# Unit tiles of an expert layer: the high and rest products of the activations joined into one 512-column product, their two halves added on VectorE

## The chip, the cores and the metric

The kernel runs on one core of a Trainium2 chip. A core has TensorE (PE, matrix products into the PSUM banks), VectorE (DVE), ScalarE (ACT) and GpSimd (POOL), each with its own instruction stream, and SyncE (SP), whose queue issues the transfers here. Engines wait for one another by semaphores. The metric is the device time of one execution in microseconds (us).

## The reference, cut to what matters

Two transformer-like blocks follow one another, on 256 tokens of width 1024, in float32. The first ends in a layer that picks, for every token, 128 of 16384 one-neuron experts; the changed part is its dense form, in which all experts are computed for all tokens and a gate matrix, zero for those not picked, selects:

```
experts = e_a * PEER_N_KEYS + e_b
gw = jax.nn.softmax(sc, axis=-1)
...
u = u_tab[eb]
act = jax.nn.gelu(jnp.einsum('td,tkd->tk', xb, u).astype(jnp.float32), approximate=False)
wts = (gb * act).astype(v_tab.dtype)
return jnp.einsum('tk,tkd->td', wts, v_tab[eb])
```

`u_tab` and `v_tab` have 16384 rows of 1024; each is streamed once, in 128 tiles of 128 experts.

## The kernel before, in words

**Split products.** A float32 product is made of three: every weight tile w is split into `w_hi` (rounded) and `w_lo` (the rest), every activation likewise, and hi·hi + hi·lo + lo·hi are summed in a PSUM bank. For a weight tile ACT writes `w_hi` (`split_high`, 128x1024), then DVE or POOL writes `w_lo` (`split_rest`). There are two buffers of each, so tile e+2 can be split only when PE has used tile e. `split_high(e)` waits for `hi_used`; `split_rest(e)` waits for `hi_ready` and for `hi_begun`, that is until PE has begun tile e-1. Weights come through a ring of four tiles, which SP fills (`fetch`), each when the `w_lo` of the tile four before is written.

**Unit tiles** (`units`, by way of `split_channels`). For each of 128 tiles of `u_tab`, PE makes 24 products of 256 columns into one bank: for each of 8 slices of the width, the weight slice stands in the array and the activations `a3_hi`, then `a3_lo`, stream past (16 products), and then `w_lo` with `a3_hi` (8 products). ACT takes the bank through Gelu into one of four slots `UNITS` (`unit_out`), and SP stores the slot to DRAM (`store_units`). Banks 4 and 5 alternate.

The 128 tiles lie in three stages. In the first (`u1`, 52 tiles) DVE first searches the best keys of every token (`best_keys`, `best_pairs`, `gate_scores`), while POOL makes the `w_lo`; ACT then takes the exponentials of the gates, and `gates` on DVE makes them a softmax. In the second (`u2`, 64 tiles, 16 turns of four) DVE makes the `w_lo` (`split_rest`), and after each tile PE makes four small products of one-hot matrices (`w`), which build the gate matrix `WT` for four tokens: DVE writes `ROWHOT` (four instructions) and, for three tiles of four, `COLUMN` (one); for the fourth, ACT writes `COLUMN` (`columns`). ACT empties the bank of each `w` (`dense`). The third stage (`u3`, 12 tiles) has units alone.

Then come 128 tiles of `v_tab` (`values`): a unit is loaded back to `UNITS_IN`, DVE multiplies it by its gate row and splits it into `gated_hi` and `gated_lo` (`gate_row`), and PE makes 12 products of 512 columns.

The order of the work on each engine is the order of the program text. Line numbers in rows are those of helpers: L962 is every matrix product, L1782 every ACT operation, L2471 `split_rest` on DVE, L870 on POOL, L2985 `ROWHOT`, L2990 `COLUMN`, L2942 to L2944 `gates`.

Of the kernel before, what the change touches and what calls it, by code (L numbers as in the profile page):

```python
# [135 lines left out]
UD = U0 + 52  # L136
U_EARLY, U_EXP, U_GATED = 52, 48, 64
U_LATE = P - U_EARLY - U_GATED
# [323 lines left out]
def build(nc, A):  # L462
    B = plan_banks()
    with ExitStack() as ctx:
# [11 lines left out]
        def sem(name):  # L476
# [50 lines left out]
        column_onehots = sb("column_onehots", [P, 2, 4, P])  # L527
        gated_hi = over("gated_high", "column_onehots", 0, [P, 4, T])
        gated_lo = over("gated_rest", "scratch", 0, [P, 4, T])
# [17 lines left out]
            y_ready mem_v merged_ready cl_ready cprob gate_sc gate_exp idx_ready onehot_ready  # L547
            p_ready silu_c ctx_abs ctx_l ctx_nk ctx_f ctx_k ctx_kd rope_arg rope_sin g_abs g_e g_l g_nk g_logf
            g_k g_kd g_H z_made dve_columns ctx_e o_root v_ms v_root rows_used v_ready
            oc_ready gdiag x3_ready ffn_center ffn_gelu x4_ready out_ready act_step dve_step zeros_ready half_added  # L550
# [66 lines left out]
        def filled(ins, name):  # L617
            ins.then_inc(bank_full[B.at[name][0]], 1)
# [150 lines left out]
        UNITS = small[:, :].rearrange("p (s t) -> p s t", s=4)  # L769
        UNITS_IN = scratch[:, 1024:2048].rearrange("p (s t) -> p s t", s=4)  # L770
        GATED = slots
# [188 lines left out]
        def _(pe):  # L960
# [68 lines left out]
            def split_channels(e, job, hi, lo_, turn, n, rest_ready, rest_count, part=0, parts=1, half=None):  # L1029
# [416 lines left out]
            with pe.Fori(0, T // 16) as i:  # L1446
                for u in range(4):
                    units(U_EARLY + u, ("u2", u), i)
                    pe.wait_ge(S["onehot_ready"], i * 4 + (u + 1))
                    if u == 0:  # L1450
                        pe.wait_ge(S["column_ready"], i + 1)
                    else:
                        pe.wait_ge(S["dve_columns"], i * 3 + u)
                    b = claim(("w", u), i)
                    for v in range(4):
                        ins = mm(b[:, hsl(v)], COLUMN[:, u % 2, v, :], ROWHOT[:, u % 2, v, :])
                    filled(ins, ("w", u))

            with pe.Fori(0, U_LATE // 4) as i:
                for j in range(4):  # L1460
                    units(U_EARLY + U_GATED + j, ("u3", j), i)

# [315 lines left out]
        def _(act):  # L1778
# [380 lines left out]
            for n in range(16):  # L2159
# [4 lines left out]
                if n in (1, 2):  # L2164
                    ins = func(CLF[:, n - 1, :], CLF[:, n - 1, :], ACT.Exp, scale=-1.0)
                    ins.then_inc(S["ctx_e"], 1)
                if n in (3, 4):
                    act.wait_ge(S["ctx_e"], n - 2)
                    func(CLF[:, n - 3, :], CLF[:, n - 3, :], ACT.Ln, bias=1.0).then_inc(S["ctx_l"], 1)
# [66 lines left out]
            with act.Fori(0, U_LATE // 4) as i:  # L2236
                for j in range(4):
                    act.wait_ge(h_out[j], i * 16 + 16 * (U_EARLY + U_GATED) // 4)
                    unit_out(("u3", j), j, i)
                    split_high(U0 + U_EARLY + U_GATED + j + 2, i, 4)  # L2240

            with act.Fori(0, P // 4 - 1) as i:
# [61 lines left out]
            for m in range(2, N_IN2):  # L2304
# [3 lines left out]
                if m in (16, 18):  # L2308
                    t = (m - 16) // 2
                    act.wait_ge(S["g_abs"], 1)  # L2310
                    func(LF[:, t, :], LF[:, t, :], ACT.Exp, scale=-1.0).then_inc(S["g_e"], 1)
                if m in (19, 20):
                    act.wait_ge(S["g_e"], m - 18)
                    func(LF[:, m - 19, :], LF[:, m - 19, :], ACT.Ln, bias=1.0).then_inc(S["g_l"], 1)
# [114 lines left out]
        def _(dve):  # L2429
# [541 lines left out]
            gate_scores(1)  # L2971
            gates(0)
            gates(1)
# [4 lines left out]
            with dve.Fori(0, T // 16) as i:  # L2978
                for u in range(4):
                    split_rest(UD + u, "lo_ready", i, 4)  # L2980
                    b, n = B.at[("w", (u - 2) % 4)]
                    dve.wait_ge(bank_full[b], i * 2 + (n if u >= 2 else n - 2))
                    for v in range(4):
                        slot = bass.ds(i * 16 + (4 * u + v), 1)
                        ins = ts(ROWHOT[:, u % 2, v, :], C("iota"), slots[:, 0, slot], slots[:, 2, slot],  # L2985
                                 ALU.is_equal, ALU.mult)
                    ins.then_inc(S["onehot_ready"], 1)
                    if u:
                        quad = bc(slots[:, 1, bass.ds(i * 16 + 4 * u, 4)], 2, P)
                        tt(COLUMN[:, u % 2], bc(C("iota"), 1, 4), quad, ALU.is_equal).then_inc(S["dve_columns"], 1)  # L2990
            with dve.Fori(0, U_LATE // 4) as i:
                for j in range(4):
                    split_rest(UD + U_GATED + j, "lo_ready", i, 4)

# [493 lines left out]
```

## Time and profile before

| | |
|---|---|
| Median of 3 runs | 1762.41 us (1762.33 to 1763.24) |
| The profiled execution | 1761.72 us |
| Its span, first to last instruction | 1759.3 us |
| TensorE busy | 1737.6 us (99%), mean granted clock 0.997 |
| TensorE weight loads busy | 1544.7 us (88%) |
| VectorE busy | 1272.6 us (72%) |
| ScalarE busy | 946.4 us (54%) |
| GpSimd busy | 442.4 us (25%) |

Products overlap in the array, so a busy TensorE says that work is always in it, not that it runs at its peak; the pace is read from the starts of the products. The unit tiles run from about 593 to 1024 us of the span, the values up to about 1380.

### The profile page before, as it was taken

The page shows a single profiled execution, that of the slowest core. Times are in us where ns is not written, and L with a number is a line of the kernel's source. Part 1 is how long each engine was busy: PE and PEld are TensorE (multiplying, and loading weights), DVE is VectorE, ACT ScalarE, POOL GpSimd, SP SyncE. Part 2 cuts the span into 40 slices and gives each one's busy share as a digit, 9 for nine tenths or more (in the row PEclk, how much of TensorE's full clock was granted, in tenths as well). Part 3 has the DMA queues.
Part 4 walks back from the last instruction along what each step waited for, and adds up shares of the span by engine and source line. Part 5 has one row for each costly group of instructions (what it writes and reads, how often), then busy time and mean ns, then how long its engine had stood idle before and what let it go on. Part 6 is the DMA issues. An engine that isn't in the chain of part 4 may idle for free.

```text
span 1759.3 us, 33071 instructions
## 1 busy us (share of the span) xinstructions
PE 1737.6 (99%) x11214; PEld 1544.7 (88%) x11214; DVE 1272.6 (72%) x2368; ACT 946.4 (54%) x1397; POOL 442.4 (25%) x209
## 2 busy tenths in 40 slices
PE   9999999999999999999999999999999999999997
PEld 7899987897989999999999988888888778779996
DVE  6777586875536798077777578888888797777777
ACT  5576587544556544577777543333333666344444
POOL 5166753302571488700000000000000000013333
PEclk9999999999999999999999999999999999999999
DMA  6754443577345477765555677677777783455553
GB/s 221 250 169 138 166 165 131 189 244 274 121 167 192 132 227 226 221 177 170 176 179 171 198 262 237 237 238 237 236 236 234 273 272 126 165 179 182 188 182 118
DMA packets 123128, 347.65 MB, mean 198 GB/s; under 512 B 13936, under 2 KB 46832, under 8 KB 122800
## 3 DMA queue, kind: packets, MB, share of 16 engines
q1 hardware_dynamic: 121536, 339.52, 59.4%
q0 software_dynamic: 1520, 7.21, 1.1%
q8 instruction: 41, 0.67, 0.1%
q14 instruction: 31, 0.25, 0.0%
HBM read 328.84 MB, written 17.83 MB: 197 GB/s over the span
## 4 chain that ended last, share of the span: by engine, by line
PE 91%; DMA 2%; DVE 2%; POOL 1%; ACT 1%; issue 1%; DVEq 0%; SPq 0%; POOLq 0%; ACTq 0%
PE banks L962 90%; DMA weight_ring<-in_stream 2%; PE banks L973 2%; POOL weight_rest L870 1%; ACT weight_high L1782 1%; DVE weight_rest L2471 1%; ACT arena L1782 0%; DMA residual<-in_x 0%; ACT scratch L1782 0%; DVE arena L3324 0%; DVE arena L2512 0%; DVE residual L3264 0%; DVE scratch L3279 0%; DVE arena L2511 0%; DVE arena L2650 0%
## 5 line engine op out<-in xcount | busy, mean ns | idle before, releaser
L1782 ACT ACTIVATE weight_high<-weight_ring 128x1024 fp32r<-128x1024 f32 x448 | 472.3, 1055 | 431.6 <-PE banks L962 322.7
L2471 DVE TENSOR_TENSOR weight_rest<-weight_ring,weight_high 128x1024 fp32r<-128x1024 f32 x300 | 368.6, 1230 | 194.9 <-ACT weight_high L1782 189.3
L870 POOL TENSOR_TENSOR weight_rest<-weight_ring,weight_high 128x1024 fp32r<-128x1024 f32 (+1 forms) x148 | 363.5, 2461 | 284.4 <-ACT weight_high L1782 202.4
L962 PE MATMUL banks<-a_high,weight_high 128*128 128x256 f32 x1216 | 304.0, 288 | 0.2 <-ACT weight_high L1782 0.2
L962 PE MATMUL banks<-a_rest,weight_high 128*128 128x256 f32 x1216 | 297.8, 283 | 0.0
L962 PEld LDWEIGHTS banks<-a_high,weight_high 128*128 128x128 f32 x1216 | 232.6, 191 | 1.5 <-issue 1.1
L962 PEld LDWEIGHTS banks<-a_rest,weight_high 128*128 128x128 f32 x1216 | 232.9, 192 | 0.3 <-issue 0.2
L962 PE MATMUL banks<-weight_high,gated_high 128*128 128x512 f32 x512 | 201.2, 393 | 0.0
L962 PE MATMUL banks<-weight_high,gated_rest 128*128 128x512 f32 x512 | 200.2, 391 | 0.0
L1782 ACT ACTIVATE arena<-banks 128x512 f32<-128x512 f32 (+4 forms) x223 | 147.2, 684 | 53.2 <-PE banks L962 38.4
L962 PE MATMUL banks<-a_high,weight_rest 128*128 128x256 f32 x1216 | 170.8, 283 | 1.0 <-POOL weight_rest L870 1.0
L962 PE MATMUL banks<-x_high,weight_high 128*128 128x256 f32 (+1 forms) x680 | 168.6, 286 | 0.1
L962 PE MATMUL banks<-x_rest,weight_high 128*128 128x256 f32 (+1 forms) x680 | 166.5, 283 | 0.0
L962 PEld LDWEIGHTS banks<-a_high,weight_rest 128*128 128x128 f32 x1216 | 156.8, 192 | 1.4 <-POOL weight_rest L870 1.4
L962 PE MATMUL banks<-weight_rest,gated_high 128*128 128x512 f32 x512 | 140.5, 395 | 0.0
L1782 ACT ACTIVATE small<-banks 128x256 f32<-128x256 f32 x128 | 49.0, 383 | 162.6 <-PE banks L962 162.6
L962 PEld LDWEIGHTS banks<-x_high,weight_high 128*128 128x128 f32 x680 | 130.1, 191 | 2.7 <-issue 1.5
L962 PEld LDWEIGHTS banks<-x_rest,weight_high 128*128 128x128 f32 x680 | 130.3, 192 | 1.6 <-issue 0.7
L962 PEld LDWEIGHTS banks<-weight_high,gated_high 128*128 128x128 f32 x512 | 96.1, 188 | 23.4
L962 PEld LDWEIGHTS banks<-weight_high,gated_rest 128*128 128x128 f32 x512 | 96.1, 188 | 21.7
L962 PEld LDWEIGHTS banks<-weight_rest,gated_high 128*128 128x128 f32 x512 | 96.1, 188 | 21.4
L3324 DVE SCALAR_TENSOR_TENSOR arena<-banks,cols,arena 128x189 f32<-128x189 f32 (+2 forms) x176 | 76.0, 432 | 42.6 <-ACT arena L1782 21.9
(365 smaller groups left out, 3100.9 us busy)
## 6 DMA issues: line engine op xcount, KB each, us to landing
weight_ring<-in_stream SPq DMA_DIRECT2D x512, 512.0 KB, 3.5
arena<-in_stream SPq DMA_DIRECT2D x66, 512.0 KB, 4.3
unit_spill<-small SPq DMA_DIRECT2D x128, 128.0 KB, 3.6
scratch<-unit_spill SPq DMA_DIRECT2D x128, 128.0 KB, 3.2
residual<-in_x SPq DMA_DIRECT2D x2, 512.0 KB, 4.1
arena<-in_mem POOLq DMA_DIRECT2D x2, 512.0 KB, 5.4
arena<-in_ctx POOLq DMA_DIRECT2D x2, 512.0 KB, 8.0
arena<-in_keys POOLq DMA_DIRECT2D x1, 1024.0 KB, 5.2
```

The lines of the kernel that those rows point to most:

```text
L870: nc.gpsimd.tensor_tensor(used_columns(e, w_lo[:, e % 2, :]), used_columns(e, raw(e)[0]), used_columns(e, w_hi[:, e % 2, :]), ALU.subtract ...
L962: return nc.tensor.matmul(out, lhsT, rhs, start=start, stop=stop, skip_group_check=True)
L973: ins = nc.tensor.transpose(b[:, k * P:(k + 1) * P], src, ident)
L1782: return nc.scalar.activation(out, in_, f, **kw)
L2471: tt(w_lo[:, e % 2, :], raw(e)[0], w_hi[:, e % 2, :], ALU.subtract).then_inc(S[ready], 1)
L3324: ins = stt(o[:, ro, wo], x[:, ri, wi], tap(k), o[:, ro, wo], ALU.mult, ALU.add)
```

## The change

The activations' two parts now stand in one tensor, `a3_both`, the rest right behind the high part. From tile 37 on (36 in `u1` stay as they were), `split_unit` lets both stream past a weight slice in one product of 512 columns: hi·hi into the first half of a bank, hi·lo into the second. The rest products add to the first half. ACT no longer reads the bank: DVE adds the halves into the slot (`sum_halves`, one `tensor_reduce`) and ACT takes Gelu of the slot in place, which frees the bank. ACT's order turns: `split_high` of the tile after next comes ahead of the Gelu. The gates' exponentials move from behind tile 48 to behind tile 38, `gates` on DVE behind the third sum. `gated_hi` moves from `column_onehots` to `scratch`, `UNITS_IN` the other way. Semaphores `ctx_e` and `g_e` become one, with the same waits, which gives `halves_added`.

```diff
-U_EARLY, U_EXP, U_GATED = 52, 48, 64
+U_EARLY, U_EXP, U_GATED = 52, 36, 64
...
-        a3_hi = over("a3_high", "residual", 0, [P, KC, T])
-        a3_lo = over("a3_rest", "act_feature_major", 0, [P, KC, T])
+        a3_both = over("a3_high_and_rest", "residual", 0, [P, 2, KC, T])
+        assert where["act_feature_major"] == where["residual"] + 4 * KC * T
+        a3_hi, a3_lo = a3_both[:, 0], a3_both[:, 1]
...
-        gated_hi = over("gated_high", "column_onehots", 0, [P, 4, T])
+        gated_hi = over("gated_high", "scratch", 1024, [P, 4, T])
...
+            def split_unit(e, job, turn, rest_ready, rest_count):
+
+                b = claim(job, turn)
+                halves = b.rearrange("p (x t) -> p x t", x=2)
+
+                def high(w):
+                    for k in range(KC):
+                        ins = mm(halves, w[:, hsl(k)], a3_both[:, :, k, :], start=(k == 0), stop=False)
+                        if k == 0:
+                            begun = ins
+                    return begun, ins
+
+                def rest(w):
+                    for k in range(KC):
+                        ins = mm(halves[:, 0, :], w[:, hsl(k)], a3_hi[:, k, :], start=False, stop=(k == KC - 1))
+                    return ins
+
+                filled(split_tile(e, turn, 4, high, rest, rest_ready, rest_count), job)
...
-            with pe.Fori(0, U_EARLY // 4) as i:
+            with pe.Fori(0, U_EXP // 4) as i:
                 for j in range(4):
                     units(j, ("u1", j), i)
+            with pe.Fori(U_EXP // 4, U_EARLY // 4) as i:
+                for j in range(4):
+                    units_by_halves(j, ("u1", j), i)
...
+            def summed_unit_out(a, job, slot, turn=None):
+
+                i_ = 0 if turn is None else turn
+                act.wait_ge(S["halves_added"], i_ * 4 + (a - U_EXP + 1))
+                free(func(UNITS[:, slot, :], UNITS[:, slot, :], ACT.Gelu), job)
...
-            for t in range(TT):
-                act.wait_ge(S["gate_sc"], t + 1)
-                func(EAB[:, t, 2, :], EAB[:, t, 2, :], ACT.Exp).then_inc(S["gate_exp"], 1)
-            for i in range(U_EXP // 4, U_EARLY // 4):
-                for j in range(4):
-                    act.wait_ge(h_out[j], i * 16)
-                    unit_out(("u1", j), j, i)
-                    split_high(U0 + j + 2, i, 4)
+            for a in range(U_EXP, U_EARLY):
+                split_high(U0 + a + 2)
+                summed_unit_out(a, ("u1", a % 4), a % 4)
+                if a == U_EXP + 1:
+                    for t in range(TT):
+                        act.wait_ge(S["gate_sc"], t + 1)
+                        func(EAB[:, t, 2, :], EAB[:, t, 2, :], ACT.Exp).then_inc(S["gate_exp"], 1)
...
             def unit_and_gates(i, u):
 
-                act.wait_ge(h_out[u], i * 16 + 16 * U_EARLY // 4)
-                unit_out(("u2", u), u, i)
                 split_high(U0 + U_EARLY + u + 2, i, 4)
+                summed_unit_out(U_EARLY + u, ("u2", u), u, i)
                 dense(i, u)
...
+            def sum_halves(b, slot):
+
+                V.tensor_reduce(UNITS[:, slot, :], b.rearrange("p (x t) -> p t x", x=2), AX.X,
+                                ALU.add).then_inc(S["halves_added"], 1)
...
+            for a in range(U_EXP, U_EARLY):
+                add_halves(a, ("u1", a % 4), a // 4)
+                if a == U_EXP + 2:
+                    gates(0)
+                    gates(1)
...
+            with dve.Fori(1, T // 16) as i:
                 for u in range(4):
...
+                    sum_halves(ps[:, b, :], (u - 2) % 4)
+                    rest_and_onehots(i, u)
...
             gate_row(0)
+            add_halves(P - 2, ("u3", 2), U_LATE // 4 - 1)
             gate_row(1)
-            for a in range(4):
+            split_rest(V0, "lo_ready")
+            add_halves(P - 1, ("u3", 3), U_LATE // 4 - 1)
+            gate_row(2)
+            for a in range(1, 4):
```

`units_by_halves` is `units` with `split_unit`, and serves `u2` and `u3` as well.

PE, the second tile of a turn of `u2`, before (`a_high` and `a_rest` are the two parts of the activations; 16 products, the first two shown, alternate):

```order
L962 MATMUL banks<-a_high,weight_high 128x256 [waits hi_ready]
L962 MATMUL banks<-a_rest,weight_high 128x256
...
L962 MATMUL banks<-a_high,weight_rest 128x256 [waits lo_ready]
L962 MATMUL banks<-a_high,weight_rest 128x256 x7
```

and the same tile now:

```order
L996 REGISTER_ALU [waits bank_free5]
L963 MATMUL banks<-a_high_and_rest,weight_high 128x512 [waits hi_ready]
L963 MATMUL banks<-a_high_and_rest,weight_high 128x512 x7
L963 MATMUL banks<-a_high_and_rest,weight_rest 128x256 [waits lo_ready]
L963 MATMUL banks<-a_high_and_rest,weight_rest 128x256 x7
```

Sixteen products of 256 columns have become eight of 512, with half as many loads of `w_hi` slices; the eight of the rest stay.

DVE, one tile of `u2` (the third of a turn), before:

```order
L2471 TENSOR_TENSOR weight_rest<-weight_ring,weight_high 128x1024 [waits hi_begun,hi_ready]
L2985 ISA [waits bank_full6]
L2985 TENSOR_SCALAR scratch<-const,expert_slots 128x128
L2990 TENSOR_TENSOR column_onehots<-const,expert_slots 128x512
```

and the same tile now (the one-hot instruction comes four times in both):

```order
L3043 REGISTER_ALU [waits bank_full4]
L3006 TENSOR_REDUCE small<-banks 128x256 [waits units_stored0]
L2503 TENSOR_TENSOR weight_rest<-weight_ring,weight_high 128x1024 [waits hi_begun,hi_ready]
L3028 ISA [waits bank_full6]
L3028 TENSOR_SCALAR scratch<-const,expert_slots 128x128
L3033 TENSOR_TENSOR column_onehots<-const,expert_slots 128x512
```

A sum of the tile two before now stands ahead of `split_rest` in every tile.

ACT, the fourth tile of a turn of `u2`, before (`small` holds the slots, `arena` the gate matrix):

```order
L1782 ACTIVATE small<-banks 128x256 [waits bank_full5,units_stored3]
L1830 REGISTER_ALU [waits ring_loaded1]
L1835 REGISTER_ALU [waits hi_used]
L1782 ACTIVATE weight_high<-weight_ring 128x1024 [waits lo_ready]
L1782 ISA [waits bank_full7]
L1782 ACTIVATE arena<-banks 128x4x128
```

and now:

```order
L1859 REGISTER_ALU [waits ring_loaded1]
L1864 REGISTER_ALU [waits hi_used]
L1811 ACTIVATE weight_high<-weight_ring 128x1024 [waits lo_ready]
L1811 ACTIVATE small<-small 128x256 [waits halves_added]
L1811 ISA [waits bank_full7]
L1811 ACTIVATE arena<-banks 128x4x128
```

The Gelu went behind `split_high`, and waits for DVE's sum where it waited for PE's bank.

## Rows read from the trace of the kernel before

**Rows 1.** The chain that ended last: start us, us, what.
```profile
610.38 119.31 PE banks L962 x992
745.73 634.79 PE banks L962 x3912
```

**Rows 2.** PE timeline in `u1`: start us, us, engine, line, operation, operands.
```profile
706.47 0.28 PE L962 MATMUL banks<-a_high,weight_high 128*128 128x256 f32 x1
706.59 0.28 PE L962 MATMUL banks<-a_rest,weight_high 128*128 128x256 f32 x1
...
708.39 1.12 PE L962 MATMUL banks<-a_high,weight_rest 128*128 128x256 f32 x8
709.35 0.28 PE L962 MATMUL banks<-a_high,weight_high 128*128 128x256 f32 x1
```

**Rows 3.** PE timeline in `u2`: a tile's start and the next.
```profile
903.22 0.36 PE L962 MATMUL banks<-a_high,weight_high 128*128 128x256 f32 x1
...
906.17 1.05 PE L962 MATMUL banks<-scratch,column_onehots 128*128 128x128 f32 x8
906.98 0.36 PE L962 MATMUL banks<-a_high,weight_high 128*128 128x256 f32 x1
```

**Rows 4.** PE timeline, 512-column tiles in the first projection.
```profile
42.03 0.39 PE L962 MATMUL banks<-weight_high,x_high 128*128 128x512 f32 x1
...
43.84 1.07 PE L962 MATMUL banks<-weight_rest,x_high 128*128 128x512 f32 x4
44.75 0.32 PE L962 MATMUL banks<-weight_high,x_high 128*128 128x356 f32 x1
```

**Rows 5.** PE timeline, a 512-column tile of the values.
```profile
1032.67 0.40 PE L962 MATMUL banks<-weight_high,gated_high 128*128 128x512 f32 x1
...
1034.51 1.10 PE L962 MATMUL banks<-weight_rest,gated_high 128*128 128x512 f32 x4
1035.45 0.40 PE L962 MATMUL banks<-weight_high,gated_high 128*128 128x512 f32 x1
```

**Rows 6.** Stretches of `u1`, `u2`, `u3`: busy us (count) by engine, clock, DMA share, GB/s.
```profile
612.00:727.00 115.00, 115.00 (x961) 115.00 (x960) 84.15 (x279) 53.04 (x81) 96.27 (x41) 1.00 0.79 228
750.00:988.00 238.00, 238.00 (x2028) 238.00 (x2027) 171.84 (x364) 173.16 (x269) 0.00 (x0) 1.00 0.59 176
994.00:1022.00 28.00, 28.00 (x236) 28.00 (x235) 12.89 (x12) 12.51 (x21) 0.00 (x0) 1.00 0.79 241
```

**Rows 7.** DVE reductions by shape: count, busy us, mean ns, idle before.
```profile
L2932 DVE TENSOR_REDUCE arena<-arena 128x128 f32<-128x2048 f32 x4 | 9.1, 2286 | 0.1
L2860 DVE TENSOR_REDUCE softmax_stats<-banks 128x2 f32<-128x512 f32 x4 | 2.7, 690 | 0.4 <-PE banks L962 0.4
L2942 DVE TENSOR_REDUCE arena<-arena 128x8 f32<-128x128 f32 x2 | 0.6, 279 | 38.4 <-ACT arena L1782 38.4
L2697 DVE TENSOR_REDUCE small<-const 128x8 f32<-128x128 f32 x1 | 0.4, 390 | 0.0
```

**Rows 8.** ACT and DVE timelines, one tile of `u2`: ACT's `split_high`, then DVE.
```profile
752.49 1.05 ACT L1782 ACTIVATE weight_high<-weight_ring 128x1024 fp32r<-128x1024 f32 x1
...
753.57 1.23 DVE L2471 TENSOR_TENSOR weight_rest<-weight_ring,weight_high 128x1024 fp32r<-128x1024 f32 x1 [0.87 <-ACT weight_high L1782]
754.71 1.11 DVE L2985 TENSOR_SCALAR scratch<-const,expert_slots 128x128 f32<-128x128 f32 x4
755.74 0.69 DVE L2990 TENSOR_TENSOR column_onehots<-const,expert_slots 128x512 f32<-128x512 f32 x1
```

**Rows 9.** ACT timeline, the tile of `u2` with `columns`, and the next Gelu.
```profile
804.85 0.38 ACT L1782 ACTIVATE small<-banks 128x256 f32<-128x256 f32 x1 [1.40 <-PE banks L962]
805.15 1.06 ACT L1782 ACTIVATE weight_high<-weight_ring 128x1024 fp32r<-128x1024 f32 x1
806.12 1.13 ACT L1782 ACTIVATE arena<-banks 128x512 f32 x1
807.02 1.25 ACT L1782 ACTIVATE column_onehots<-const,expert_slots 128x128 f32<-128x128 f32 x4
808.30 0.63 ACT L1782 ACTIVATE column_onehots<-column_onehots 128x512 f32<-128x512 f32 x1
808.84 0.37 ACT L1782 ACTIVATE small<-banks 128x256 f32<-128x256 f32 x1
```

**Rows 10.** Timelines of DVE, ACT and PE around the gates in `u1`.
```profile
700.91 0.39 ACT L1782 ACTIVATE small<-banks 128x256 f32<-128x256 f32 x1 [1.49 <-PE banks L962]
734.00 1.28 ACT L1782 ACT_TABLE_LOAD   x1
735.30 0.51 ACT L1782 ACTIVATE arena<-arena 128x128 f32<-128x128 f32 x2
735.71 0.29 DVE L2942 TENSOR_REDUCE arena<-arena 128x8 f32<-128x128 f32 x1 [38.42 <-ACT arena L1782]
740.98 1.22 PE L962 MATMUL banks<-a_high,weight_rest 128*128 128x256 f32 x8 [0.31 <-POOL weight_rest L870]
```

More of the change, by code:

```diff
@@ L769, in build @@
         UNITS = small[:, :].rearrange("p (s t) -> p s t", s=4)
-        UNITS_IN = scratch[:, 1024:2048].rearrange("p (s t) -> p s t", s=4)
+        UNITS_IN = column_onehots[:, :, :, :].rearrange("p u v n -> p (u v n)").rearrange("p (s t) -> p s t", s=4)
         GATED = slots
@@ L1447, in _ @@
                 for u in range(4):
-                    units(U_EARLY + u, ("u2", u), i)
+                    units_by_halves(U_EARLY + u, ("u2", u), i)
                     pe.wait_ge(S["onehot_ready"], i * 4 + (u + 1))
@@ L1460, in _ @@
                 for j in range(4):
-                    units(U_EARLY + U_GATED + j, ("u3", j), i)
+                    units_by_halves(U_EARLY + U_GATED + j, ("u3", j), i)
             def split_sums(e, name, hi, lo_, turn, n, rest_ready, rest_count, last=False):
@@ L2310, in _ @@
                     act.wait_ge(S["g_abs"], 1)
-                    func(LF[:, t, :], LF[:, t, :], ACT.Exp, scale=-1.0).then_inc(S["g_e"], 1)
+                    func(LF[:, t, :], LF[:, t, :], ACT.Exp, scale=-1.0).then_inc(S["forget_exp"], 1)
                 if m in (19, 20):
-                    act.wait_ge(S["g_e"], m - 18)
+                    act.wait_ge(S["forget_exp"], TT + m - 18)
                     func(LF[:, m - 19, :], LF[:, m - 19, :], ACT.Ln, bias=1.0).then_inc(S["g_l"], 1)
@@ L2971, in _, with add_halves @@
             gate_scores(1)
-            gates(0)
-            gates(1)
+            def sum_halves(b, slot):
+                V.tensor_reduce(UNITS[:, slot, :], b.rearrange("p (x t) -> p t x", x=2), AX.X,
+                                ALU.add).then_inc(S["halves_added"], 1)
+            def add_halves(a, job, turn):
+                dve.wait_ge(h_out[a % 4], a // 4 * 16)
+                sum_halves(arrived(dve, job, turn), a % 4)
+            for a in range(U_EXP, U_EARLY):
[3 more added lines that the diff above has]
+                    gates(1)
             for t in range(TT):
@@ L2977, in _ @@
             ts(slots[:, 3, :], slots[:, 1, :], -1.0, None, ALU.mult).then_inc(S["slots_negated"], 1)
-            with dve.Fori(0, T // 16) as i:
-                for u in range(4):
[L2980 to L2990, printed above, removed]
@@ L2991, in _, with rest_and_onehots @@
-            with dve.Fori(0, U_LATE // 4) as i:
-                for j in range(4):
-                    split_rest(UD + U_GATED + j, "lo_ready", i, 4)
+            def rest_and_onehots(i, u):
+                split_rest(UD + u, "lo_ready", i, 4)
+                b, n = B.at[("w", (u - 2) % 4)]
+                dve.wait_ge(bank_full[b], i * 2 + (n if u >= 2 else n - 2))
+                for v in range(4):
+                    slot = bass.ds(i * 16 + (4 * u + v), 1)
+                    ins = ts(ROWHOT[:, u % 2, v, :], C("iota"), slots[:, 0, slot], slots[:, 2, slot],
+                             ALU.is_equal, ALU.mult)
+                ins.then_inc(S["onehot_ready"], 1)
+                if u:
+                    quad = bc(slots[:, 1, bass.ds(i * 16 + 4 * u, 4)], 2, P)
+                    tt(COLUMN[:, u % 2], bc(C("iota"), 1, 4), quad, ALU.is_equal).then_inc(S["dve_columns"], 1)
@@ new lines, in _ @@
+            for u in range(4):
+                if u >= 2:
+                    add_halves(U_EARLY + u - 2, ("u2", u - 2), 0)
+                rest_and_onehots(0, u)
+            with dve.Fori(1, T // 16) as i:
+                for u in range(4):
+                    b, n = B.at[("u2", (u - 2) % 4)]
+                    dve.wait_ge(bank_full[b], i * B.per[("u2", u)] + (n if u >= 2 else n - B.per[("u2", u)]))
+                    dve.wait_ge(h_out[(u - 2) % 4], i * 16 + 16 * (U_EARLY // 4 + (0 if u >= 2 else -1)))
+                    sum_halves(ps[:, b, :], (u - 2) % 4)
+                    rest_and_onehots(i, u)
@@ L2995, in _ @@
+            for n in range(U_LATE):
+                if n < 2:
+                    add_halves(U_EARLY + U_GATED + n - 2, ("u2", n + 2), T // 16 - 1)
+                else:
+                    add_halves(U_EARLY + U_GATED + n - 2, ("u3", (n - 2) % 4), (n - 2) // 4)
+                split_rest(UD + U_GATED + n, "lo_ready")
             for u in range(4):
```

15 lines of the change are left out of this document (9 added, 6 removed).

## The prediction

> **What bounds the kernel now.** I began with the chain that ended last: TensorE's products alone fill 119 us of it from 610 on and 635 us from 746 to the end of the values [rows 1]. In the three stretches of the unit stages PE is busy for every microsecond, at a granted clock of 1.00, the upper of its two levels (2.4 GHz); DVE and ACT stand at 72% and 73% in `u2`, and less than half in `u3` [rows 6]. So a unit tile lasts as long as PE needs to start its products, and only time taken from PE counts, as long as DVE and ACT keep up.
>
> What a tile costs PE is read from starts, not from durations, since products overlap. In `u1` a tile of 24 products runs from 706.47 to 709.35, 2.88 us, 120.0 ns from start to start [rows 2]. In `u2` a tile with its small `w` products runs from 903.22 to 906.98, 3.76 us, of which the units take 2.95 and `w` 0.81 [rows 3]. A turn of four tiles is 15.04 us.
>
> **What the change takes from PE.** 16 + 64 + 12 = 92 tiles are joined. In each, eight pairs of 256-column products become eight products of 512 columns: 736 pairs. A pair costs 240.0 ns now [rows 2]. A 512-column product is in the trace twice: 12 of them from 42.03 to 44.75, 226.7 ns each [rows 4], and 12 from 1032.67 to 1035.45, 231.7 ns each [rows 5]. The saving is 13.3 or 8.3 ns a pair: 736 × 13.3 = 9.8 us, or 6.1 us. From below it is bounded by nothing: no row shows a moving operand whose two runs of 256 lie 8 KB apart, and a product of 512 can't be shown by these rows to be cheaper in that form. I take 226.7, because the first projection, like the joined tile, streams activations that stand still in memory past weights that change, at a full clock; in the values the moving operand is rewritten for every tile. A tile is then 2.88 − 0.107 = 2.77 us, in `u2` 3.76 − 0.107 = 3.65, and a turn 14.61.
>
> In these rows the fixed part of a product is 13.3 ns: 120.0 against 256/2.4 = 106.7, and 226.7 against 213.3 [rows 2, 4]. The Trainium skill (TensorE: Matmul & The Clock Gate, Part 1, "Wait — 56ns, not 53.3ns?") puts warm products at N/2.4 GHz plus some 2.5 ns each; by that alone a joined pair saves 2.5 ns, 1.8 us in all, and the kernel lands at 1760.6. The trace disagrees with that figure for these float32 products, so it is a rival with a small chance.
>
> **What the change adds to DVE: the sum.** One `tensor_reduce` a tile, 128x256 from 128x512 of a bank, its pairs 256 elements apart; the trace has no such instruction. The nearest row is the reduction of 512 elements from banks, 690 ns [rows 7]. The other end: a 128-element reduction takes 390 ns where it reads with a stride and 279 ns where it doesn't, 0.87 ns more an element; were that so here, 512 elements would cost 0.44 us more, and the sum S = 1.13 us [rows 7]. I take 0.69, because that row has the size and the source; the row with the stride reads another memory and has a quarter of the size.
>
> What S must stay under is worked out from the loop that engines close in `u2`. ACT takes Gelu only behind DVE's sum, then `dense`, in one tile of four `columns`, then the `split_high` that DVE's `split_rest` waits for. By starts in ACT's row that is 0.30 for Gelu, 0.90 for `dense`, 1.82 for `columns` and 1.06 for `split_high`, 4.08 us [rows 9]. Two hand-overs between engines stand in it, 0.03 each (`split_high` ends at 753.54, `split_rest` starts at 753.57) [rows 8]. On DVE a tile is `split_rest` 1.14, row-hots 1.03 and the column 0.60 to its end less the 0.09 by which starts overlap: 2.77, and three such tiles 8.31 [rows 8]. Between and behind them stand three sums, two of which overlap the next instruction by 0.09. The loop that passes through `columns` once takes 4.08 + 0.06 + 8.31 − 0.18 + 3S = 12.27 + 3S for four tiles. With S = 0.69 it is 14.34, under PE's 14.61 by 0.27: the sums are hidden, with little over. What hides them is DVE's idle time, such as the 0.87 us ahead of a `split_rest` [rows 8], and ACT's 1.40 ahead of Gelu [rows 9]. The whole gain holds up to S = 0.78; at 0.92 `u2` is back at 15.04; at 0.99 it gives back the 3.0 us that `u1` and `u3` bring (28 tiles × 0.107).
>
> On this the Trainium skill (Vector Engine (DVE) Microarchitecture Reference, §5.2, Measured stream behaviour on trn2) has a rule against the change: a source that hops 4 KiB with every element ran at 1.73 ns a column instead of 1.054. By it 512 elements take some 0.89 us, and with the 0.15 that the 690 ns leave over 512 × 1.054 about 1.04, an estimate; the sum would then be 1765.0. The same section has a one-source form that alternates between two regions, two words read for one written, at full rate. Both are for SBUF, and no row here shows either from a bank.
>
> In `u1` and `u3` S has room. In `u1` POOL makes the rests and DVE's search is over: DVE idles from 697.29 (38.42 before 735.71) [rows 10]. Sum and Gelu take 0.69 + 0.39 behind the tile's last product, and its bank is wanted only one tile, 2.77 us, later. In `u3` sum and `split_rest` are 0.69 + 1.23 [rows 7, 8], under 2.77.
>
> **What it moves.** The first sum, that of tile 36, needs DVE, whose search ends at 697.29; PE ends that tile at about 700.9, where ACT's Gelu of it started [rows 10]. 3.6 us are left; behind that point each microsecond that the search ended later would cost one.
>
> The exponentials now stand between two Gelus while tiles 38 to 40 run. Ahead of them ACT loads a table, 1.28, then 0.51 for them [rows 10], then `split_high` 1.06 [rows 9], a second table 1.28, and Gelu 0.39: 4.5 us from the end of one Gelu to the end of the next. The first ends some 1.1 behind PE's end of tile 37 (0.69 + 0.39), so the next ends 5.6 behind it, two tiles being 5.55; with hand-overs and the issue of a table I put PE's stall for the bank at tile 40 at 0.3. At the old place PE waited 0.31 for `weight_rest` [rows 10]. I set the two against each other: nothing. `gates` on DVE (two reductions of 0.29 among them) falls into its idle time.
>
> `split_high` ahead of Gelu brings every `w_hi` forward and costs nothing; a late Gelu is late for the bank two tiles later, and for SP, which stores the slot and then issues the next fetch. That fetch waits for the `w_lo` of the tile four before too, which is not earlier than the Gelu, so SP's queue stays as it is. The DMA share in `u3` is 0.79 at 241 GB/s [rows 6]; a pace of 2.77 makes it 250 and 0.82: hidden.
>
> At the end of `u3` the last two sums go between `gate_row` and the first rests of the values. The first rest of the values stands behind one more sum than before, the second behind two, 0.69 and 1.38 us; PE wants a rest only behind eight products, 1.85 us, of each tile [rows 5], and DVE is idle for half of `u3`: hidden. `gated_hi` and `UNITS_IN` change places in memory; the values' pace of 2.78 us [rows 5] I leave as it is.
>
> **The sum.** PE −9.8; sums, order, exponentials, transfers 0. The span goes from 1759.3 to 1749.5, the profiled execution from 1761.72 to 1751.9. The median of the runs is 0.69 above that execution, so the forecast is **1752.6 us**, 0.56% less.
>
> **The rivals.**
>
> *Partly.* The sum lies between 0.78 and 0.91, so that `u2` gives part of its gain back, or the products go at the 231.7 ns of the values. The second gives 1762.4 − 6.1 = 1756.3; S = 0.85 gives a turn of 14.82, 16 × 0.21 = 3.4 less gained, 1756.0. For it speaks that the loop has 0.27 us to spare over four tiles, against it that both rows for the likeliest case are close in kind. Chance 0.18.
>
> *About even.* S between 0.91 and 1.06: at 1.04 a turn is 15.39, 16 × 0.35 = 5.6 lost in `u2` against 3.0 won elsewhere, 1765.0. Within 0.2%, 3.5 us, which is about what a measurement of this kernel can tell from no change. Chance 0.13.
>
> *Slower: the sum becomes the pace of `u2`.* From S = 1.06 on the loop through `columns`, not PE, sets a turn and the kernel is slower by over 3.5 us (16 × 0.41 = 6.5 against 3.0). At the strided end, 1.13, a turn is 15.66, 16 × 0.62 = 9.9 lost, 3.0 won: 1769.3. For it: the strided row [rows 7], and a DVE with little to spare: 10.48 + 4S a turn by the same rows, 15.0 at that end. Against it: that row is of 128 elements, and an instruction's fixed part may be all that it shows. Chance 0.13.
>
> *Hardly any saving.* Each of the two runs of a joined product is started anew, so that it costs nearly what the pair did: from 1762.4 at 240 ns to 1759.9 at a quarter of the saving. For it speaks that no row shows such an operand, against it that 512 columns are one instruction in both rows. The Trainium skill's figure above lies between, at 1760.6. Chance 0.04.
>
> **How the numbers follow.** The likeliest case has 0.52, and its own range is 1751.2 to 1756.0 (the stall at tile 40 made 0.3 us either way, some hand-overs longer). Under 1751.2 lies little, as 226.7 is the cheapest 512-column product that the trace has; a loss at the exponentials that goes away altogether would give 0.3 more. With the partial case, hardly any saving and the even case, up to 1765.0, the range holds some 0.83; the slower case and the edges stay out. Range 1750.8 to 1765.0. Faster by over 3.5 us are the likeliest and the partial case, with 0.70 − 0.01 for the partial one's edge, 0.69; within it the even case and hardly any saving, 0.17; slower 0.14, where 0.01 is for the even case's upper edge.
>
> **What the profile after would show.** The reduction's row: near 0.69 us, and under 0.78. PE's starts: 226.7 ns between 512-column products, 2.77 us a tile in `u1` and `u3`, 14.61 a turn in `u2`, with no wait for `weight_rest` or the slots that recurs there. DVE still with some idle time in `u2`, ACT waiting there for the sum and not DVE for `split_high`. One stall of about 0.3 us near tile 40, and none of 0.31 behind tile 48. The values' tiles at 2.78. The forecast is wrong if the reduction is above 0.78, when DVE has no idle time and PE waits for `weight_rest` once in four tiles; if products of 512 start 240 ns apart; or if the search ends after PE has finished tile 36, which would show as one long stall in `u1`.

## The result and the profile after

| | before | after |
|---|---|---|
| Median | 1762.37 us of 4 runs (1762.31 to 1763.24) | 1747.82 us of 4 runs (1747.25 to 1749.12) |
| Ratio | | 0.9918, 95% interval 0.9906 to 0.9930 |
| The profiled execution | 1761.72 us | 1749.12 us |
| Its span | 1759.3 us | 1747.3 us |

The change takes 14.5 us off. The forecast was 9.8, 1752.6 us in a range from 1750.8 to 1765.0: the sign was right, the size was not, and the time lies under the range.

The unit tiles come first. PE in `u1`, and in `u3` at the end of the units (start, duration, operation, count):

```profile
697.68 2.00 PE L963 MATMUL banks<-a_high_and_rest,weight_high 128*128 128x512 f32 x8
699.52 1.11 PE L963 MATMUL banks<-a_high_and_rest,weight_rest 128*128 128x256 f32 x8
700.48 2.00 PE L963 MATMUL banks<-a_high_and_rest,weight_high 128*128 128x512 f32 x8
...
706.06 2.00 PE L963 MATMUL banks<-a_high_and_rest,weight_high 128*128 128x512 f32 x8
...
709.31 2.10 PE L963 MATMUL banks<-a_high_and_rest,weight_high 128*128 128x512 f32 x8 [0.30 <-ACT small L1811]
...
985.94 2.00 PE L963 MATMUL banks<-a_high_and_rest,weight_high 128*128 128x512 f32 x8
987.78 1.12 PE L963 MATMUL banks<-a_high_and_rest,weight_rest 128*128 128x256 f32 x8
988.74 2.00 PE L963 MATMUL banks<-a_high_and_rest,weight_high 128*128 128x512 f32 x8
```

A joined tile takes 2.79 to 2.80 us from start to start, where it took 2.88 [rows 2] and 2.77 was forecast. Its eight 512-column products fill 1.84 us, 230.0 ns each, not 226.7. The wait of 0.30 at tile 40 (counted from 0, as in the forecast) is there; by the starts it costs more, since the tile ahead of it takes 3.25 us (706.06 to 709.31), 0.46 above the others.

A tile of `u2` on PE, and under it the same stage on DVE:

```profile
883.52 2.09 PE L963 MATMUL banks<-a_high_and_rest,weight_high 128*128 128x512 f32 x8
885.45 1.11 PE L963 MATMUL banks<-a_high_and_rest,weight_rest 128*128 128x256 f32 x8
886.40 1.05 PE L963 MATMUL banks<-scratch,column_onehots 128*128 128x128 f32 x8
887.21 0.47 PE L963 MATMUL banks<-a_high_and_rest,weight_high 128*128 128x512 f32 x1
```

```profile
820.24 0.69 DVE L3006 TENSOR_REDUCE small<-banks 128x256 f32<-128x512 f32 x1 [0.31 <-PE banks L963]
821.65 1.23 DVE L2503 TENSOR_TENSOR weight_rest<-weight_ring,weight_high 128x1024 fp32r<-128x1024 f32 x1 [0.72 <-ACT weight_high L1811]
...
828.80 1.22 DVE L2503 TENSOR_TENSOR weight_rest<-weight_ring,weight_high 128x1024 fp32r<-128x1024 f32 x1 [0.23 <-PE banks L963]
...
832.42 1.23 DVE L2503 TENSOR_TENSOR weight_rest<-weight_ring,weight_high 128x1024 fp32r<-128x1024 f32 x1 [0.16 <-PE banks L963]
```

The tile takes 3.69 us instead of 3.76 [rows 3]. The sum takes 0.69, and DVE still waits for PE in each turn (0.31, 0.23 and 0.16), so PE sets the pace. Once a turn DVE also waits 0.72 for ACT's `split_high`, which the forecast had not expected; PE loses nothing by it. The groups and the windows of `u2` say so too (busy us and count by engine, clock, DMA share, GB/s):

```profile
L3006 DVE TENSOR_REDUCE small<-banks 128x256 f32<-128x512 f32 x92 | 63.1, 686 | 48.7 <-PE banks L963 48.7
```

```profile
752.00:982.00 230.00, 230.00 (x1498) 208.51 (x1498) 207.12 (x420) 176.66 (x263) 0.00 (x0) 1.00 0.58 177
```

DVE went from 72% to 90% busy in `u2` [rows 6], and PE never waits there.

Now what the forecast had at nothing. The values of the kernel before begin and end at these products (`gated_high` first, the product of `arena` behind the last):

```profile
1024.33 0.39 PE L962 MATMUL banks<-weight_high,gated_high 128*128 128x512 f32 x1
...
1379.43 2.13 PE L962 MATMUL banks<-weight_ring,arena 128*32 128x512 f32 x16
```

and those of the changed kernel, with one of its tiles between (from `gated_high` to `gated_high`):

```profile
1016.67 0.40 PE L963 MATMUL banks<-weight_high,gated_high 128*128 128x512 f32 x1
...
1019.42 0.39 PE L963 MATMUL banks<-weight_high,gated_high 128*128 128x512 f32 x1
...
1021.23 1.07 PE L963 MATMUL banks<-weight_rest,gated_high 128*128 128x512 f32 x4
1022.14 0.39 PE L963 MATMUL banks<-weight_high,gated_high 128*128 128x512 f32 x1
...
1364.95 1.92 PE L963 MATMUL banks<-weight_ring,arena 128*32 128x512 f32 x16
```

A values tile takes 2.72 us, where it took 2.78 [rows 5]; 128 of them last 348.28 us instead of 355.10. Of PE's work in the values only the address of `gated_high` was changed: the same 512-column products now start every 226.7 ns on average and not every 231.2 (231.7 in the tile of [rows 5]). The table splits the difference of the two profiled executions by stage.

| stretch | before | after | difference |
|---|---|---|---|
| up to the first product of the values | 1024.33 | 1016.67 | −7.66 |
| the values | 355.10 | 348.28 | −6.82 |
| behind them | 379.87 | 382.35 | +2.48 |

The last row is no effect of the change: its work is the same, and over the profiled executions of all the kernels here that stretch lasts between 378.9 and 382.4 us, with no order in which edit has which (378.9 is the changed kernel with buffers moved alone, `after_256_off` below). The first two add up to 14.48, which is what the medians show.

### The profile page after: what moved, and what is told of

It is laid out like the page before. It is cut to its first block, busy times and chain, and to the rows that moved or that the text cites. A ratio compares the mean times of both kernels' runs of the same rounds, so it can differ in the third digit from the quotient of the medians.

```text
span 1747.3 us, 31716 instructions
## 1 busy us (share of the span) xinstructions
PE 1724.5 (99%) x10478; PEld 1507.1 (86%) x10478; DVE 1330.6 (76%) x2460; ACT 956.8 (55%) x1397; POOL 442.3 (25%) x209
## 4 chain that ended last, share of the span: by engine, by line
PE 92%; DVE 2%; DMA 2%; ACT 1%; POOL 1%; issue 1%; DVEq 0%; SPq 0%; POOLq 0%; ACTq 0%
PE banks L963 90%; DMA weight_ring<-in_stream 2%; PE banks L974 2%; POOL weight_rest L871 1%; ACT weight_high L1811 1%; DVE weight_rest L2503 0%; ACT arena L1811 0%; DMA residual<-in_x 0%; ACT scratch L1811 0%; DVE arena L3386 0%; DVE residual L3326 0%; DVE scratch L3341 0%; DVE arena L2543 0%; DVE arena L2544 0%; DVE arena L2682 0%
## 5 line engine op out<-in xcount | busy, mean ns | idle before, releaser
L963 PE MATMUL banks<-a_high_and_rest,weight_high 128*128 128x256 f32 (+1 forms) x1568 | 298.8, 338 | 0.3 <-ACT small L1811 0.3
L963 PEld LDWEIGHTS banks<-a_high_and_rest,weight_high 128*128 128x128 f32 x1568 | 235.4, 190 | 24.6 <-issue 1.0
L963 PE MATMUL banks<-a_high_and_rest,weight_rest 128*128 128x256 f32 x1152 | 160.8, 282 | 0.7 <-POOL weight_rest L871 0.7
L963 PEld LDWEIGHTS banks<-a_high_and_rest,weight_rest 128*128 128x128 f32 x1152 | 153.9, 190 | 8.8 <-POOL weight_rest L871 0.9
L3006 DVE TENSOR_REDUCE small<-banks 128x256 f32<-128x512 f32 x92 | 63.1, 686 | 48.7 <-PE banks L963 48.7
L963 PE MATMUL banks<-weight_high,x_high 128*128 128x512 f32 (+1 forms) x240 | 93.3, 389 | 5.1 <-ACT weight_high L1811 4.1
L963 PE MATMUL banks<-x_high,weight_rest 128*128 128x256 f32 (+1 forms) x680 | 95.8, 284 | 1.1 <-POOL weight_rest L871 1.1
```

The source lines that it names most:

```text
L963: return nc.tensor.matmul(out, lhsT, rhs, start=start, stop=stop, skip_group_check=True)
L3006: V.tensor_reduce(UNITS[:, slot, :], b.rearrange("p (x t) -> p t x", x=2), AX.X, ALU.add).then_inc(S["halves_added"], 1)
```

## The experiments

**Is it the place of `gated_high`?** The change moves `gated_high` to `scratch` and the loaded units to `column_onehots`. The first kernel is the one before with these two lines alone:

```diff
-        gated_hi = over("gated_high", "column_onehots", 0, [P, 4, T])
+        gated_hi = over("gated_high", "scratch", 1024, [P, 4, T])
-        UNITS_IN = scratch[:, 1024:2048]...
+        UNITS_IN = column_onehots[:, :, :, :]...
```

> The kernel before with one edit: gated_high in scratch, the loaded units in column_onehots; no product is joined. Theory P (the place of gated_high sets the pace of the values): a values tile takes 2.72 us as after the change, not 2.78; 128 x 0.053 = 6.8 us less, about 1755.6, the unit tiles still 2.88 and 3.76. Theory J (the values run faster because the units ahead of them are joined): no change, 1762.4.

The second is the changed kernel with these two lines undone.

> The changed kernel with gated_high back in column_onehots and the loaded units back in scratch. Theory P: the unit tiles keep 2.79 and 3.69, a values tile is back at 2.78; 1747.8 + 6.8 = 1754.6. Theory J: 1747.8, values at 2.72.

They gave 1755.81 us (0.9961 of before, 0.9948 to 0.9975) and 1755.84 us (0.9965, 0.9953 to 0.9977). The change is two changes of nearly the same size, and within the intervals they add up. The rows that show the pace of the values are the products of `weight_rest`, four a tile; the last two numbers are the first and last start, 127 tiles apart. The changed kernel, then `places_alone`, then `join_alone`:

```profile
L963 PE MATMUL banks<-weight_rest,gated_high x512: 388/389/389, 1018.5 to 1364.6; 128*128 128x512 f32 x171
```

```profile
L962 PE MATMUL banks<-weight_rest,gated_high x512: 388/389/389, 1027.6 to 1373.7; 128*128 128x512 f32 x171
```

```profile
L963 PE MATMUL banks<-weight_rest,gated_high x512: 390/396/399, 1018.2 to 1371.2; 128*128 128x512 f32 x171
```

346.1, 346.1 and 353.0 us: theory P holds, J falls. The joined tiles ahead of them have nothing to do with it.

**Which property of the place?** The buffer, its region, or the address. The kernel before with 64 unused bytes a partition ahead of `column_onehots`, and the changed one with `gated_high` 64 bytes further on:

```diff
+        sb("pad", [P, 16])
         column_onehots = sb("column_onehots", [P, 2, 4, P])
```

```diff
         scratch = sb("scratch", [P, 2048])
+        sb("pad", [P, 32])
...
-        gated_hi = over("gated_high", "scratch", 1024, [P, 4, T])
+        gated_hi = over("gated_high", "scratch", 1040, [P, 4, T])
```

> The kernel before with 64 unused bytes a partition ahead of column_onehots, which moves it and gated_high in it from address 224192 to 224256; no other edit. Theory A (where the start of gated_high lies to a multiple of 128 bytes decides: 224192 is an odd multiple of 64): values at 2.72 us, 1755.6. Theory B (the buffer or its region decides, or the transfers of the loaded units into scratch): values stay at 2.78, 1762.4.

> The changed kernel with gated_high 64 bytes further on in scratch (from 184448 to 184512, an odd multiple of 64); 128 unused bytes behind scratch make the room. Theory A: values back at 2.78 us, about 1754.6. Theory B: values stay at 2.72, 1747.8.

The first took 1765.06 us (1.0011, 1.0002 to 1.0020), the second 1754.39 (0.9957, 0.9944 to 0.9971). Both theories fall. B falls because the values became slow inside `scratch`; A falls because the address 224256, an even multiple of 64, is slower still. `before_64_on`, then `after_64_off`:

```profile
L963 PE MATMUL banks<-weight_rest,gated_high x512: 390/393/404, 1026.5 to 1381.1; 128*128 128x512 f32 x171
```

```profile
L964 PE MATMUL banks<-weight_rest,gated_high x512: 388/395/398, 1019.2 to 1373.0; 128*128 128x512 f32 x171
```

354.6 and 353.8 us. The second kernel told more than was asked: its padding also moved the activations of the units by 128 bytes and left their weights in place, and its joined tiles slowed down as well, from 2.79 us to 2.82 and 2.80 in turn:

```profile
994.91 2.03 PE L964 MATMUL banks<-a_high_and_rest,weight_high 128*128 128x512 f32 x8
996.78 1.12 PE L964 MATMUL banks<-a_high_and_rest,weight_rest 128*128 128x256 f32 x8
997.73 2.02 PE L964 MATMUL banks<-a_high_and_rest,weight_high 128*128 128x512 f32 x8
```

The tiles of `u1` that are not joined went the other way. With the same move of the activations their 24 products of 256 columns took 2.85 us (2.84 here) instead of 2.88 [rows 2], so what follows is about products of 512 columns alone:

```profile
682.72 2.06 PE L964 MATMUL banks<-a_high_and_rest,weight_high 128*128 128x256 f32 x16
684.62 1.11 PE L964 MATMUL banks<-a_high_and_rest,weight_rest 128*128 128x256 f32 x8
685.56 2.06 PE L964 MATMUL banks<-a_high_and_rest,weight_high 128*128 128x256 f32 x16
```

In the values the operand that is loaded into the array had been moved, in the units the one that streams past it. What the two have in common is the distance between them. Three kernels for that: the changed kernel with 64 bytes ahead of every buffer, so that all distances stay; the kernel before with 192 bytes ahead of `column_onehots`; and the changed kernel with `gated_high` and the activations moved by 256 bytes.

```diff
+        sb("pad", [P, 16])
         ring = sb("weight_ring", [P, RING, 1024])
```

> The changed kernel with 64 unused bytes ahead of weight_ring, so that every buffer behind it moves by 64 bytes and none to another. Theory R (what counts is how the stationary operand lies to the moving one, multiples of 512 bytes apart being fast): nothing changes, values 2.72 us, joined tiles 2.79, 1747.8. Theory S (the stationary operand's own address counts): both are slow, values near 2.78, joined tiles near 2.82 as with the 64 bytes in scratch, 1747.8 + 7.7 + 2.6, about 1758.

```diff
+        sb("pad", [P, 48])
         column_onehots = sb("column_onehots", [P, 2, 4, P])
```

> The kernel before with 192 unused bytes ahead of column_onehots: gated_high at 224384, a multiple of 512 away from weight_high (32896), in its old buffer. Theories R and S: values at 2.72 us, 1762.4 - 6.8 = 1755.6. Theory B (the buffer or its region, together with the offset in scratch, or the transfers into scratch): slow as before, 1762.4 or more.

```diff
         scratch = sb("scratch", [P, 2048])
+        sb("pad", [P, 64])
...
-        gated_hi = over("gated_high", "scratch", 1024, [P, 4, T])
+        gated_hi = over("gated_high", "scratch", 1088, [P, 4, T])
```

> The changed kernel with gated_high 256 bytes further on in scratch, and 256 unused bytes behind scratch, which move the activations of the units by 256 too. Theory R with a period of 512 bytes: values near 2.78 us, joined tiles near 2.82, about 1757. With a period of 256: values 2.72, joined tiles 2.79, 1747.8.

They gave 1748.05 us (0.9921, 0.9906 to 0.9936), 1756.18 (0.9963, 0.9949 to 0.9976) and 1747.38 (0.9918, 0.9902 to 0.9933). The rows, in this order:

```profile
L964 PE MATMUL banks<-weight_rest,gated_high x512: 388/389/389, 1019.2 to 1365.3; 128*128 128x512 f32 x171
```

```profile
L963 PE MATMUL banks<-weight_rest,gated_high x512: 388/389/389, 1026.3 to 1372.5; 128*128 128x512 f32 x171
```

```profile
L964 PE MATMUL banks<-weight_rest,gated_high x512: 388/389/389, 1018.9 to 1365.0; 128*128 128x512 f32 x171
```

346.1, 346.2 and 346.1 us. Theory R holds, with a period of 256 bytes and not 512; S falls with `after_all_64`, in which `gated_high` lies at the very address, 184512, that was slow in `after_64_off`. All eight kernels, by the addresses that the programs give (bytes in a partition; the other halves, buffers and the rest part of the weights lie at multiples of 2048 from the first, and `gated_rest` has distance 0 in each):

| kernel | `gated_high` | `weight_high` | distance, modulo 256 | first to last start, us, by the rounded rows |
|---|---|---|---|---|
| after | 184448 | 32896 | 0 | 346.1 |
| places_alone | 184448 | 32896 | 0 | 346.1 |
| before_192_on | 224384 | 32896 | 0 | 346.2 |
| after_256_off | 184704 | 32896 | 0 | 346.1 |
| after_all_64 | 184512 | 32960 | 0 | 346.1 |
| join_alone (as before) | 224192 | 32896 | 64 | 353.0 |
| after_64_off | 184512 | 32896 | 64 | 353.8 |
| before_64_on | 224256 | 32896 | 128 | 354.6 |

Three things stay open. In the values the distance from `gated_high` to `gated_rest`, the other loaded operand, changed by the same bytes, so that the values alone can't tell the two relations apart; in the joined tiles the loaded weights stayed and only the streaming activations moved, and at `after_all_64` and `after_256_off`, where that distance is a multiple of 256 bytes again, they are back at 2.79 us; for the streaming operand's part I rest on them. Two kernels with remainder 64 differ by 0.8 us, so the remainder does not say all. And the slow pace is not that of every product: in the kernel before, the starts in a tile of the values lie 236, 232, 227 and 226 ns apart, the same again, and then twice 236 and 231, with products of `gated_rest` among the slow ones. The distance is shown to set the pace of a stage, and not how it does so.

**Why 230.0 ns and not 226.7?** Either the operand in two runs costs it, or the neighbours do, eight products of 256 columns before and behind. The rest products were made 512 columns wide too:

```diff
-    ins = mm(halves[:, 0, :], w[:, hsl(k)], a3_hi[:, k, :], start=False, ...)
+    ins = mm(halves, w[:, hsl(k)], a3_both[:, :, k, :], start=False, ...)
```

> The changed kernel with the eight rest products of the joined tiles made 512 columns wide as well: they add rest x rest to the second half, which the reference's split leaves out. Theory W (a joined product costs 230 ns and not 226.7 because it follows 256-column products): all sixteen at 226.7, a tile 3.63 us, 92 x 0.83 = 77 us more, 1825. Theory O (the operand in two runs costs it): sixteen at 230.1, a tile 3.68, 82 us more, 1830.

It took 1826.32 us in one run. Two of its tiles of `u3`:

```profile
1062.98 1.98 PE L963 MATMUL banks<-a_high_and_rest,weight_high 128*128 128x512 f32 x8
1064.79 1.98 PE L963 MATMUL banks<-a_high_and_rest,weight_rest 128*128 128x512 f32 x8
1066.61 1.98 PE L963 MATMUL banks<-a_high_and_rest,weight_high 128*128 128x512 f32 x8
```

Eight products take 1.81 us, 16 of them 3.63: 226.7 ns each, with the same operand in two runs. Theory W holds, and O falls. In the starts of the changed kernel the extra lies in the first products behind the switch (233, 236, 228, 233 and 231 ns, then 226 and 227), and a little comes back in the first of 256 columns (113 instead of 120). A switch there and back costs some 20 ns a tile. In `u2` the joined products stand behind the 128-column products of `w`, and eight take 1.93 us there (883.52 to 885.45), 0.12 over 8 × 226.7; for the products of 256 columns that place cost 0.07 (2.95 us a tile [rows 3] against 2.88 [rows 2]).

**How near is the sum to setting the pace?** One more reduction stood ahead of the sum in 15 turns of `u2`, of 256 elements (`m` 128) or 512 (`m` 256):

```diff
+    V.tensor_reduce(unused[:, u, :], ps[:, b, :].rearrange("p (x t) -> p x t", x=2)[:, :, 0:m], AX.X, ALU.add)
     sum_halves(ps[:, b, :], (u - 2) % 4)
```

> The changed kernel with one more reduction ahead of each sum of 15 turns of u2, over 256 elements of the same bank into an unused buffer, some 0.42 us by the rows at 128 and 512 elements, 0.33 to the next start. Theory L (the loop from sum over Gelu, dense, columns and split_high back to split_rest closes at 12.27 + 3S): S 1.02, a turn 15.32 instead of 14.74, 15 x 0.58 = 8.7 us more, 1756.5. Theory D (DVE's own work decides, 10.48 + 4S = 14.55, which is under 14.74): no change, 1747.8.

> The same with 512 elements, 0.69 us, 0.60 to the next start. Theory L: S 1.29, a turn 16.13, 15 x 1.39 = 20.9 us more, 1768.7. Theory D: a turn 10.48 + 4 x 1.29 = 15.62, 15 x 0.88 = 13.2 us more, 1761.0.

They took 1754.00 us (0.9952, 0.9936 to 0.9969) and 1764.62 (1.0015, 1.0005 to 1.0024). DVE with 256 elements, from one wait for `split_high` to the next, a turn apart, and then with 512:

```profile
826.02 1.23 DVE L2504 TENSOR_TENSOR weight_rest<-weight_ring,weight_high 128x1024 fp32r<-128x1024 f32 x1 [1.02 <-ACT weight_high L1812]
...
836.17 0.42 DVE L3045 TENSOR_REDUCE unused<-banks 128x2 f32<-128x256 f32 x1
836.51 0.68 DVE L3007 TENSOR_REDUCE small<-banks 128x256 f32<-128x512 f32 x1
...
841.30 1.23 DVE L2504 TENSOR_TENSOR weight_rest<-weight_ring,weight_high 128x1024 fp32r<-128x1024 f32 x1 [1.02 <-ACT weight_high L1812]
```

```profile
827.57 1.23 DVE L2504 TENSOR_TENSOR weight_rest<-weight_ring,weight_high 128x1024 fp32r<-128x1024 f32 x1 [0.75 <-ACT weight_high L1812]
...
843.65 1.23 DVE L2504 TENSOR_TENSOR weight_rest<-weight_ring,weight_high 128x1024 fp32r<-128x1024 f32 x1 [0.75 <-ACT weight_high L1812]
```

A turn takes 15.28 and 16.08 us; theory L had 15.32 and 16.13, theory D 14.75 and 15.62. The loop through `columns` decides, while DVE stands idle for 1.02 and 0.75 us of each turn ahead of that `split_rest`. The whole cost came out lower than expected, 6 and 17 us where L had 8.7 and 20.9, because the first turns go at the old pace, about 14.75: of the sixteen, the first of which has no extra reduction, five with 256 elements and two with 512. I read this as the lead of DVE and ACT over PE, which has to be used up before PE feels a longer loop; no run varies that lead.

**The exponentials at their old place.** `U_EXP + 1` and `U_EXP + 2` became `U_EXP + 13` and `U_EXP + 14`.

> The changed kernel with the gates' exponentials behind tile 50 and gates behind the 51st sum, near their old place. Theory N (the move is worth nothing by itself): one stall of 0.3 us for a bank there in place of the 0.30 at tile 40, the u1 tiles from 37 on as long in all. Theory G (the early place saves the 0.4 us that u1 won beyond its products): the tiles from 37 to the end of u1 take about 0.4 us more, 45.6 instead of 45.25.

It took 1747.58 us in one run. Both theories fall: the tiles from 37 on take 44.70 us, not 45.25 or more, and PE does not wait. The last tile but one and the last of `u1`, and ACT beside them:

```profile
737.40 2.00 PE L963 MATMUL banks<-a_high_and_rest,weight_high 128*128 128x512 f32 x8
...
740.19 2.00 PE L963 MATMUL banks<-a_high_and_rest,weight_high 128*128 128x512 f32 x8
...
742.99 0.27 PE L974 MATMUL banks<-const,arena 128*128 128x128 f32 x1
```

```profile
738.83 1.28 ACT L1811 ACT_TABLE_LOAD   x1
740.13 0.51 ACT L1811 ACTIVATE arena<-arena 128x128 f32<-128x128 f32 x2
740.55 1.04 ACT L1811 ACTIVATE weight_high<-weight_ring 128x1024 fp32r<-128x1024 f32 x1
741.61 1.28 ACT L1811 ACT_TABLE_LOAD   x1
742.90 0.42 ACT L1811 ACTIVATE small<-small 128x256 f32<-128x256 f32 x1
```

The Gelu is as late as at tile 40, but the bank that it frees is wanted only by the first tile of `u2`, behind 4.1 us of other products. This is half a microsecond less on PE than the change has, and too little for the medians to show.

## Why the prediction was wrong

**The step that failed** is the sentence that the values' pace of 2.78 us is left as it is. The move of `gated_high` was put at nothing since it changes no instruction; it was worth 6.8 us of 14.5. The sum that the prediction shows had the clue in it: 226.7 and 231.7 ns for the same form at the same clock, in [rows 4] and [rows 5]. I explained the difference instead of asking what made it, with a sentence that was wrong besides: in the first projection the weights stream past the activations, as they do in the values, not the other way round. With the reason open, the range should have held a values stage at 226.7, 128 × 12 × 5 ns = 7.7 us less.

**The joined products** were mis-sized, the mechanism was right. Forecast 9.8 us; 64 tiles of `u2` gave 0.073 each and 28 others 0.087, 7.1 us in all. `rest_512` shows where the rest went: into the switches between widths, 0.020 us a tile in `u1` and `u3` and 0.034 in `u2`, where those behind `w` are dearer for the wider products. The bounds in [rows 4] and [rows 5] held it; 226.7 was taken for a reason that was none. Without the move of `gated_high` the time is the 1755.84 of `join_alone`, within the range. The Trainium skill (TensorE: Matmul & The Clock Gate, Part 1, "Wait — 56ns, not 53.3ns?") has 2.5 ns a product beyond its columns; no run here agrees, as `rest_512` and the values keep 13.3 (226.7 − 213.3).

**The sum on DVE** came out as forecast, 686 ns for 690. The Trainium skill (Vector Engine (DVE) Microarchitecture Reference, §5.2, Measured stream behaviour on trn2) has a slow and a fast case for hopping sources in SBUF; by the slow one it would have been 1.04 us, an estimate, and this read of a bank went with the fast one. The loop of 12.27 + 3S was right to within 0.05 us at both doubled sums. At S = 0.69 it gives 14.34, 0.41 under the turn of 14.75; of that, the profile shows 0.23 as a wait of DVE for PE within the loop (at 828.80), while the 0.16 at 832.42 comes behind the sum that ACT waits for.

**The exponentials** make PE wait 0.30 as forecast, but by the starts they cost it 0.56 (the tiles from 37 to the end of `u1` took 45.25 us, 16 × 2.793 being 44.69). They were set against the 0.31 of [rows 10], and there too the wait was the smaller part: the kernel before lost some 1.0 us in all (the same tiles took 47.1 us, 16 × 2.88 being 46.1), so that the move brought 0.4. `exps_late` shows that the order with `split_high` ahead of Gelu could have had the other 0.55 too.

**The rivals.** One came near: *Partly*, in its second form, had the joined products at 231.7 ns and 6.1 us, and they came at 230.0 and 7.1, though by the switches and not by the pace of the values. The others did not come. The one on the other side needed S from 1.06 on; at the 1.02 of `sum_plus_256` a turn was 15.28, as the forecast's loop has it. DMA stayed clear, at a share of 0.82 and 242 GB/s in `u3`.

## What to carry to other kernels

Read the start-to-start time of every form of product over the whole trace before a change is costed: where one form has two paces at one clock, find out why, since the gap between them may be had for nothing. A buffer that only changes its address is an edit with a price. For float32 products of 512 columns, put what is loaded into the array and what streams past it at a distance that is a multiple of 256 bytes, and try it with a pad; for narrower ones try it first, since those of 256 columns ran a little faster at a remainder of 128. And a loop between engines is costed by adding what stands in it once round, not by how busy each of them is; here the sum was right to 0.05 us a turn, at both points where the loop decided.

## What the runs showed of the hardware

The distance in a partition between the loaded and the streaming operand sets the pace of a stage of float32 products of 512 columns: 226.7 ns a product at multiples of 256 bytes, on average 231.2 to 232.3 at remainders of 64 and 128. It showed in the values by moving the loaded operand, and in the joined unit tiles by moving the streaming one (2.79 us a tile, and 2.80 to 2.82). For 256 columns the one remainder that was run, 128, was the faster (2.85 us a tile and not 2.88). Other remainders were not run, and what it is in the memory that two such operands share stays open.

Products of 512 columns behind products of 256 start slower for about five products, together with what comes back some 20 ns a change there and back; in `rest_512`, where all products of a tile in `u3` have one width, this does not occur. Pairs that lie 1 KB apart in a bank cost a DVE reduction nothing: 686 ns, against 690 for one over contiguous halves (and 685 for the added one of `sum_plus_512`, over the same bank).
